# Keys and values of five past blocks by seven block products instead of eight, in a transformer layer on eight cores

## The chip, the cores and the metric

One Trainium2 chip, all eight NeuronCores, one launch. A core owns 256 of the 2048 tokens and computes for itself all that its tokens need; the cores exchange nothing. The metric is the device time in microseconds of the slowest core.

## The reference

One layer over x of 2048 tokens x 1024 features, float32. h = RMSNorm(x); proj = h w_in gives seven parts of 512 columns: attention queries Q, keys K, values V, and for a gated recurrence RQ, F (forget), I (values), GATE. Differential attention has 4 heads with two softmax maps each, masked by chunks of 64 tokens; q and k are normalised in groups of 64. The recurrence, S = diag(f) S + (1 - f) v^T, o = S^T q, has 4 heads of width 128. Both results go through w_out and a residual sum, then through a SwiGLU feed-forward of width 2816. Every token attends to, and the recurrence runs over, all tokens before it, so each core needs K, V, F and I of all earlier tokens. A core's input is laid out as eight blocks of 256 tokens: block 0 its own, blocks 1 to 7 the past in reverse order.

## The kernel before, in words

Every float32 operand is split into a high part (fp32r) and a low part (the rest); a product is three fp32r matmuls, high x high, high x low, low x high. ScalarE (ACT) makes high parts by copying, VectorE (DVE) low parts by subtracting. All engines run lists written out in order by hand, joined by semaphores; there is no scheduler. SyncE (SP) issues the DMAs, in order.

Three stages share SBUF and PSUM:
- **Projection** (`project_own_and_keys`, L108). 38 units; a unit is one 128-token tile against 512 columns, 8 slabs of 128 features x 3 = 24 matmuls of 512 columns into one PSUM bank (L573 to L575). The order is K and V of blocks 0 and 1, Q, then K, V of block 2, RQ, K, V of block 3, GATE, K, V of blocks 4 to 7 (L122 to L127). Weights and x arrive as 512 KB pieces in a ring (L144 to L155); `split_high` (L328) and `split_low` (L415) split them. Each block's squares are summed on ACT, folded on GpSimd (POOL, L314 to L319), summed over features by a matmul with ones (`sum_squares`, L532), and become 1/rms for scaling. `finish` (L363 on ACT, L455 on DVE) takes a unit out of PSUM: V is scaled and stored; K and Q are squared, summed by heads, scaled (L461 to L466), turned by PE (`turn_norm`, L542) two units later, split again (`norm_high` L353, `norm_low` L445) and stored to HBM as `keys` and `queries` (L269). Four banks take turns. The F weights are split after GATE, the I weights at the last units, block 0's x stays in SBUF to the end.
- **Mixing** (`mix_tokens`, L679). Eight rounds of 16 slots. A slot is a quarter of an F or I unit of one block (`quarter`, L1203: 12 matmuls of 256 columns, L1220 to L1222, or 6 of 512, L1227 to L1229), and besides it scores of one attention unit (`score`, L1233, from key banks of 512 tokens loaded by `load_keys`, L821), turned weights (L1272), weights x values (L1288) and states (L1298). In round 0 scores stand at slots 2 to 9, first four key banks of one map, then four of the other. DVE masks each bank and takes its maximum (L1099), ACT exponentiates 2048 keys at once (L982), DVE combines both maps (L1120). The first turning stands at slot 13.
- **Feed-forward** (`feed_forward`, L1408): w_out, gate, up and down in 74 pieces of 512 KB, split like the others.

SP's order at the end of the projection is: masks, queries of head 0, two values stores, the last keys' four stores, three key loads, two values stores, a key load (L853 to L870).

Of the kernel before, what the change touches and what calls it, by code (L numbers as in the profile page):

```python
# [6 lines left out]
P = 128  # L7
D = 1024
SEQ = 2048
# [3 lines left out]
TT = TB // P  # L13
# [94 lines left out]
def project_own_and_keys(nc, block, s, sems, x_t, x_first, w_in, lambdas, mid, rstd_bc, own_hi, own_lo,  # L108
                         x_hi0, x_lo0, w_a, w_b, mixed):
# [8 lines left out]
    PRODS = 4  # L118
    NORM_LAG = 2
    STORE_LAG = NORM_LAG + 1  # L120

    units = [(g, b, i) for g in (K, V) for b in range(2) for i in range(TT)] + [(Q, 0, i) for i in range(2)]  # L122
    for b in range(2, BLOCKS - 2):
        units += [(g, b, i) for g in (K, V) for i in range(TT)]
        units += [({2: RQ, 3: GATE}[b], 0, i) for i in range(2)] if b in (2, 3) else []

    units += [(g, b, i) for g in (K, V) for b in range(BLOCKS - 2, BLOCKS) for i in range(TT)]  # L127
    N = len(units)
    first = [units.index((K, b, 0)) for b in range(BLOCKS)]
    last_unit = {}  # L130
    for n, (g, b, i) in enumerate(units):
        last_unit[g] = n
        if g in (K, V):
            last_unit["x", b] = n

    def weights(g, quarters=range(4)):
        return [("w", g, k) for k in quarters]

    def tokens(b):
        return [("x", b, k) for k in range(2)]  # L140


    pieces_at = {n: [] for n in range(-1, N + 3)}
    pieces_at[-1] = tokens(0)[:1] + weights(K, (0, 1)) + tokens(0)[1:] + weights(K, (2, 3))  # L144
    pieces_at[0] = tokens(1)
    pieces_at[1] = weights(V, (0, 1))
    pieces_at[2] = weights(V, (2, 3))
    for n, g in ((4, Q), (last_unit[Q] + 1, RQ), (last_unit[RQ] + 1, GATE), (last_unit[GATE] + 1, G_F)):
        pieces_at[n] += weights(g, (0, 1))
        pieces_at[n + 1] += weights(g, (2, 3))  # L150
    for b in range(2, BLOCKS):
        pieces_at[first[b] - 3] += tokens(b)
    pieces_at[N - 3] += weights(G_I, (0, 1))
    pieces_at[N - 2] += weights(G_I, (2, 3))
# [10 lines left out]
    with ExitStack() as ctx:  # L165
# [45 lines left out]
        def buffer_of(g):  # L211
            return w_a if g in (K, G_I) else w_v if g == V else w_b

        def x_buffer(b):
            return 0 if b == 0 else 1 + (b - 1) % 2
# [1785 lines left out]
```

## Time and profile before

| what | value |
|---|---|
| median of 2 runs | 761.67 us (748.96 and 774.38) |
| profiled execution | 750.86 us |
| its span, first to last instruction | 749.1 us |
| PE busy | 723.9 us, 4388 matmuls |
| DVE busy | 397.0 us |
| ACT busy | 351.3 us |
| POOL busy | 101.6 us |
| DMA | 116.21 MB, mean 155 GB/s |

The profiled execution is one execution; all spans and durations come from it. PE's busy time counts a matmul from its start to its modelled end, and matmuls overlap; the distance between starts is the pace. An engine's wait tells what released it, not whether the wait delayed the end.

### The profile page before, as it was taken

The page shows a single profiled execution, that of the slowest core. Times are in us where ns is not written, and L with a number is a line of the kernel's source. Part 1 is how long each engine was busy: PE and PEld are TensorE (multiplying, and loading weights), DVE is VectorE, ACT ScalarE, POOL GpSimd, SP SyncE. Part 2 cuts the span into 40 slices and gives each one's busy share as a digit, 9 for nine tenths or more (in the row PEclk, how much of TensorE's full clock was granted, in tenths as well). Part 3 has the DMA queues.
Part 4 walks back from the last instruction along what each step waited for, and adds up shares of the span by engine and source line. Part 5 has one row for each costly group of instructions (what it writes and reads, how often), then busy time and mean ns, then how long its engine had stood idle before and what let it go on. Part 6 is the DMA issues. An engine that isn't in the chain of part 4 may idle for free.

```text
span 749.1 us, 11125 instructions; the slowest of 8 cores (738.2 to 749.1 us)
## 1 busy us (share of the span) xinstructions
PE 723.9 (97%) x4388; PEld 623.2 (83%) x4388; DVE 397.0 (53%) x613; ACT 351.3 (47%) x479; POOL 101.6 (14%) x94
## 2 busy tenths in 40 slices
PE   3998999999999899999999999999999999999998
PEld 3886898888888888888898989898888888888886
DVE  4663736374254345363737282634785656576541
ACT  5644645554424254352616262635756434355430
POOL 3200220232300970010302020000100000000000
PEclk9999999999999999999999999999999999999999
DMA  8476568556096747342624253353784465663901
GB/s 241 148 165 155 141 140 225 113 170 141 11 230 168 190 157 193 105 158 68 187 71 156 74 180 95 131 180 130 243 249 146 155 216 174 203 204 126 310 1 56
DMA packets 67731, 116.21 MB, mean 155 GB/s; under 512 B 5056, under 2 KB 32960, under 8 KB 67680
## 3 DMA queue, kind: packets, MB, share of 16 engines
q1 hardware_dynamic: 67632, 115.37, 53.0%
q8 instruction: 35, 0.57, 0.3%
q0 software_dynamic: 48, 0.13, 0.1%
q14 instruction: 16, 0.13, 0.1%
HBM read 99.76 MB, written 15.73 MB: 154 GB/s over the span
## 4 chain that ended last, share of the span: by engine, by line
PE 51%; DVE 2%; ACT 1%; issue 1%; ACTq 0%; DVEq 0%
PE ff_prod L1889 5%; PE ff_prod L1887 5%; PE ff_prod L1888 5%; PE ff_prod L1851 3%; PE ff_prod L1852 3%; PE ff_prod L1853 3%; PE mix_prod L1220 3%; PE mix_out L1288 3%; PE mix_prod L1221 3%; PE mix_prod L1222 3%; PE mix_prod L1227 2%; PE mix_prod L1229 2%; PE mix_prod L1228 2%; PE mix_state L1298 1%; PE mix_turned L1272 1%; PE mix_scores L1244 1%
## 5 line engine op out<-in xcount | busy, mean ns | idle before, releaser
L1652 DVE TENSOR_TENSOR ff_w_lo<-ff_raw,ff_w_hi 128x1024 fp32r<-128x1024 f32 x74 | 87.8, 1230 | 23.3 <-ACT ff_w_hi L1553 23.0
L1553 ACT ACTIVATE ff_w_hi<-ff_raw 128x1024 fp32r<-128x1024 f32 x74 | 73.4, 1052 | 21.9 <-PE ff_prod L1853 21.2
L1099 DVE CUSTOM_DVE_ANT_0 mix_expo<-mix_scores,mix_past_mask 128x512 f32<-128x512 f32 x48 | 33.1, 690 | 73.5 <-PE mix_scores L1245 73.5
L1887 PE MATMUL ff_prod<-ff_w_hi,ff_h_hi 128*128 128x512 f32 (+1 forms) x192 | 71.9, 374 | 0.0
L1889 PE MATMUL ff_prod<-ff_w_hi,ff_h_lo 128*128 128x512 f32 (+1 forms) x192 | 71.4, 372 | 0.0
L1888 PE MATMUL ff_prod<-ff_w_lo,ff_h_hi 128*128 128x512 f32 (+1 forms) x192 | 71.3, 371 | 0.0
L993 ACT ACTIVATE mix_wt<-mix_turned 128x512 f32<-128x512 f32 x32 | 19.2, 599 | 62.0 <-PE mix_turned L1272 61.7
L1889 PEld LDWEIGHTS ff_prod<-ff_w_hi,ff_h_lo 128*128 128x128 f32 x192 | 36.2, 188 | 6.4
L1888 PEld LDWEIGHTS ff_prod<-ff_w_lo,ff_h_hi 128*128 128x128 f32 x192 | 36.2, 189 | 6.1
L1887 PEld LDWEIGHTS ff_prod<-ff_w_hi,ff_h_hi 128*128 128x128 f32 x192 | 36.2, 188 | 6.1
L1099 DVE CUSTOM_DVE_ANT_0 mix_expo<-mix_scores,mix_own_mask 128x512 f32<-128x512 f32 x16 | 11.1, 691 | 51.8 <-PE mix_scores L1245 51.8
L1220 PE MATMUL mix_prod<-in_x_hi_own,in_w_b_hi 128*128 128x256 f32 x128 | 38.2, 298 | 0.0
L1220 PE MATMUL mix_prod<-in_x_hi_past,in_w_b_hi 128*128 128x256 f32 x128 | 37.9, 296 | 0.0
L1221 PE MATMUL mix_prod<-in_x_lo_own,in_w_b_hi 128*128 128x256 f32 x128 | 36.6, 286 | 0.0
L1222 PE MATMUL mix_prod<-in_x_hi_own,in_w_b_lo 128*128 128x256 f32 x128 | 36.6, 286 | 0.0
L1221 PE MATMUL mix_prod<-in_x_lo_past,in_w_b_hi 128*128 128x256 f32 x128 | 36.1, 282 | 0.0
L1222 PE MATMUL mix_prod<-in_x_hi_past,in_w_b_lo 128*128 128x256 f32 x128 | 36.1, 282 | 0.0
L982 ACT ACTIVATE mix_expo<-mix_expo,all_neg_max 128x2048 f32<-128x2048 f32 x16 | 32.1, 2007 | 4.8 <-DVE all_neg_max L1108 4.6
L1851 PE MATMUL ff_prod<-ff_w_hi,ff_f_hi 128*128 128x512 f32 x88 | 34.3, 390 | 0.0
L1853 PE MATMUL ff_prod<-ff_w_hi,ff_f_lo 128*128 128x512 f32 x88 | 34.2, 389 | 0.0
L1852 PE MATMUL ff_prod<-ff_w_lo,ff_f_hi 128*128 128x512 f32 x88 | 34.2, 389 | 0.0
L314 POOL TENSOR_TENSOR all_attended<-all_attended 128x512 f32<-128x512 f32 x8 | 12.6, 1573 | 153.5 <-ACT all_attended L326 153.5
(289 smaller groups left out, 1937.4 us busy)
## 6 DMA issues: line engine op xcount, KB each, us to landing
mix_keys<-keys SPq DMA_DIRECT2D x64, 256.0 KB, 4.8
proj_raw<-in_w_in SPq DMA_DIRECT2D x26, 512.0 KB, 8.1
ff_raw<-in_w_gate SPq DMA_DIRECT2D x22, 512.0 KB, 5.6
ff_raw<-in_w_up SPq DMA_DIRECT2D x22, 512.0 KB, 5.1
ff_raw<-in_w_down SPq DMA_DIRECT2D x22, 512.0 KB, 6.7
mix_v<-values SPq DMA_DIRECT2D x30, 256.0 KB, 4.1
proj_raw<-in_x_t SPq DMA_DIRECT2D x13, 512.0 KB, 7.3
keys<-proj_stage_hi SPq DMA_DIRECT2D x16, 256.0 KB, 3.9
```

The source lines that it names most:

```text
L1099: nc.vector.tensor_tensor_reduce(out=expo[:, m, n * BANK:(n + 1) * BANK], in0=scores[k % 2][:], in1=mask, scale=1.0, scalar=2 * MASKED, op ...
L1220: pe.matmul(dst, wh[:, c, feat], xh[:, c, :], start=c == 0, stop=False)
L1221: pe.matmul(dst, wh[:, c, feat], xl[:, c, :], start=False, stop=False)
L1222: last = pe.matmul(dst, wl[:, c, feat], xh[:, c, :], start=False, stop=c == KS - 1)
L1553: nc.scalar.activation(w_hi[i % SPLITS][:], raw[i % RING][:], ACT.Copy).then_inc(hi_made, 1)
L1652: nc.vector.tensor_tensor(w_lo[i % SPLITS][:], raw[i % RING][:], w_hi[i % SPLITS][:].bitcast(F32), ALU.subtract).then_inc(lo_made, 1)
L1851: pe.matmul(out[:], hi[:, k, tok], wh[:, cols], start=first, stop=False)
L1852: pe.matmul(out[:], hi[:, k, tok], wl[:, cols], start=False, stop=False)
L1853: last = pe.matmul(out[:], lo[:, k, tok], wh[:, cols], start=False, stop=final)
L1887: pe.matmul(out, h_hi[:, k + m, tok], wh[:, m, :], start=k + m == 0, stop=False)
L1888: pe.matmul(out, h_hi[:, k + m, tok], wl[:, m, :], start=False, stop=False)
L1889: last = pe.matmul(out, h_lo[:, k + m, tok], wh[:, m, :], start=False, stop=k + m == KS - 1)
```

## The change

For past blocks 3 to 7 a block's 256 x 1024 tokens times the 1024 x 1024 of K and V weights is treated as a 2 x 2 by 2 x 2 block product: two token tiles, two feature halves, K and V. Instead of eight half products (four units) seven are made, as in Strassen's method in Winograd's form, on sums and differences of x's and of the weights' blocks. A product is 4 slabs x 3 = 12 matmuls. Three weight blocks (the first K half, the second K half, the second V half) are used as they are, four combinations (t1 to t4) are made once, from K and V weights loaded a second time in pairs (`w_pair`, a new input that the host lays out). POOL makes four sums or differences of x per block (`combine_x`), ACT and DVE split seven operands per block (`a_high`, `a_low`), and DVE adds products to get K and V (`add_product`); the second of the K tiles and of the V tiles also accumulate in PSUM on an earlier product.

```
+    BANKS = {"p6": 4, "p7": 1, "p4": 1, "p5": 2, "p3": 2}
+    PRODUCTS = ("p1", "p6", "p7", "p5", "p2", "p4", "p3")
...
+    jobs = [(g, 0, i) for g in (K, Q, V, RQ, GATE) for i in range(2)]
+    OWN = len(jobs)
+    jobs += [(g, b, i) for b in range(1, PLAIN + 1) for g in (V, K) for i in range(TT)]
+    FIRST = len(jobs)
+    SEVEN = range(PLAIN + 1, BLOCKS)
+    jobs += [(p, b, 0) for b in SEVEN for p in PRODUCTS]
...
+    for n in range(job(4, 0), N):
+        step = max(n - 6, (21, 22, 22, 23, 23, 24, 25)[n - job(4, 0)] if n < job(5, 0) else 0)
+        works_at[step].append(("a", jobs[n][1], (n - FIRST) % NP))
+    SUMMED_AFTER = {10: 1, 14: 2, 17: 3, job(3, 5): 4, **{job(b - 1, 4): b for b in range(5, BLOCKS)}}
...
+    works_at[job(last, 1)] += [("w", G_F, 0), ("w", G_F, 1)]
+    works_at[job(last, 2)] += [("w", G_F, 2), ("w", G_F, 3)]
+    works_at[job(last, 3)] += [("again", 0), ("again", 1)]
+    works_at[job(last, 6)] += [("w", G_I, 0)]
+    works_at[N] += [("w", G_I, 1)]
+    works_at[N + 1] += [("w", G_I, 2), ("w", G_I, 3)]
...
+            step = max(step, gone - (gone > FIRST))
...
+                if step == 0:
...
+                    out = nc.gpsimd.tensor_tensor(s1_work, a21, a22, ALU.add)
...
+                    out = nc.gpsimd.tensor_tensor(s2_work, s1_work, a11, ALU.subtract)
...
+                    out = nc.gpsimd.tensor_tensor(a21, a11, a21, ALU.subtract)
...
+                    out = nc.gpsimd.tensor_tensor(a12, a12, s2_work, ALU.subtract)
...
+                nc.vector.tensor_tensor(lo, a_source(b, pos), hi.bitcast(F32), ALU.subtract).then_inc(a_lo, 1)
...
+                nc.vector.tensor_tensor(out, prod[bank_of(n)][:], kept, ALU.add).then_inc(added, 1)
+                dve.wait_ge(added, sum_of(b, p))
+                dve.sem_inc(prod_free[bank_of(n)], 1)
...
+                for k in range(HALF):
+                    pe.matmul(out[:], ah[:, k, :], bh[:, k, :], start=k == 0 and p in ("p1", "p6", "p7", "p5"), stop=False, skip_group_check=True)
+                    pe.matmul(out[:], ah[:, k, :], bl[:, k, :], start=False, stop=False, skip_group_check=True)
+                    last = pe.matmul(out[:], al[:, k, :], bh[:, k, :], start=False, stop=k == HALF - 1, skip_group_check=True)
```

So the job list is: own K, Q, V, RQ, GATE; V and K of blocks 1 and 2 as plain units; 35 products. A step n of each engine's list belongs to PE's job n. Squares of a block are taken in four quarter passes. Block 1's squares are summed after job 10, its first V tile. Block 0's x gives its place to operands and is loaded and split again (`again`) after the third product of block 7; the F weights take their place after its second, the I weights after its fourth product. A slot of the ring that block 7's x leaves is loaded one step sooner in SP's list than the step at which it is left (`gone > FIRST`).

In mixing, round 0 scores the first three key banks of both maps and then the fourth of both, and the last K norm and the last two I pieces come into its lists:

```
+    FIRST_SCORES = [(r, n) for r in range(2) for n in range(KEY_BANKS - 1)] + [(r, KEY_BANKS - 1) for r in range(2)]
...
+            sp.wait_ge(*before.t4_free)
+            for k in range(K_RING):
+                load_keys(k)
+            for store in before.store_last_values:
                 store(sp)
+            for k in range(K_RING, KEY_BANKS + 2):
+                load_keys(k)
             before.store_last_keys(sp)
-            sp.wait_ge(*before.splits)
-            for k in range(K_RING - 1):
+            for k in range(KEY_BANKS + 2, 2 * KEY_BANKS):
                 load_keys(k)
...
+                if b == 0:
+                    mask_scores(0, 0, 0)
+                    before.last_norm_low(dve)
+                    dve.wait_ge(*before.turned_free[1])
+                    nc.vector.memset(fill_bank[:], 0.0).then_inc(fill_cleared, 1)
+                    mask_scores(0, 0, 1)
+                    before.last_weights_low[0]()
+                    mask_scores(0, 0, 2)
+                    scale_gates(0, 0)
+                    mask_scores(0, 1, 0)
+                    before.last_weights_low[1]()
+                    dve.wait_ge(*before.splits)
+                    for n in range(1, KEY_BANKS - 1):
+                        mask_scores(0, 1, n)
+                    scale_gates(0, 1)
+                    for r in range(2):
+                        mask_scores(0, r, KEY_BANKS - 1)
+                        maximum(0, r)
+                    combine(0)
...
+                    if b == 0 and slot == 1:
+                        before.turn_last_norm(pe)
```

In the feed-forward, loads 4 to 7 move ahead of SP's waits for the end of mixing, and these waits get one more:

```
+            for i in range(4, RING):
+                load(i)
             sp.wait_ge(*before.masked)
             sp.wait_ge(*before.weighed)
+            sp.wait_ge(*before.states_added)
```

## Rows read from the trace of the kernel before

**Rows 1.** The page: span, and busy time of the engines.
```profile
span 749.1 us, 11125 instructions; the slowest of 8 cores (738.2 to 749.1 us)
...
PE 723.9 (97%) x4388; PEld 623.2 (83%) x4388; DVE 397.0 (53%) x613; ACT 351.3 (47%) x479; POOL 101.6 (14%) x94
```

**Rows 2.** PE's waits, whole run: who, for whom, us in total, times, longest.
```profile
PE proj_prod L573 <- DVE proj_x_lo L420: 2.9, 1, 2.9
PE mix_turned L1272 <- DVE mix_expo L1120: 2.7, 3, 1.0
PE mix_scores L1244 <- issue: 1.9, 1, 1.9
```

**Rows 3.** Timeline of PE, last V unit: start us, duration; six matmuls apart.
```profile
239.30 0.39 PE L573 MATMUL proj_prod<-proj_w_vhi,in_x_hi_past 128*128 128x512 f32 x1
...
240.67 0.39 PE L573 MATMUL proj_prod<-proj_w_vhi,in_x_hi_past 128*128 128x512 f32 x1
```

**Rows 4.** Stretches: length, busy PE, PEld, DVE, ACT, POOL, clock, DMA share, GB/s.
```profile
0.00:18.70 18.70, 7.12 (x22) 5.72 (x23) 8.55 (x13) 10.34 (x13) 6.77 (x12) 1.00 0.88 242
...
135.00:180.00 45.00, 45.00 (x208) 37.17 (x207) 19.79 (x27) 21.40 (x33) 10.71 (x10) 1.00 0.60 144
```

**Rows 5.** Groups of instructions: busy us, mean ns, idle before.
```profile
L426 DVE SCALAR_TENSOR_TENSOR in_w_b_lo<-proj_raw,in_w_b_hi 128x512 fp32r<-128x512 f32 x32 | 22.3, 739 | 3.7 <-ACT in_w_b_hi L343 2.5
...
L343 ACT ACTIVATE in_w_b_hi<-proj_raw 128x512 fp32r<-128x512 f32 x32 | 20.5, 711 | 1.1 <-DMA proj_raw<-in_w_in 0.9
...
L443 DVE RECIPROCAL in_rstd_bc<-proj_rms_bc 128x256 f32<-128x256 f32 x8 | 14.0, 1753 | 1.2
...
L450 DVE SCALAR_TENSOR_TENSOR proj_stage_lo<-proj_turned,proj_qk_gs,proj_stage_hi 128x512 fp32r<-128x512 f32 x18 | 13.4, 745 | 33.8 <-ACT proj_stage_hi L360 33.2
...
L466 DVE SCALAR_TENSOR_TENSOR proj_norm<-proj_prod,all_rstd,proj_head_rrms 128x512 f32<-128x512 f32 x9 | 6.8, 751 | 0.3
...
L1771 DVE TENSOR_TENSOR ff_h_lo<-ff_gained,ff_h_hi 128x512 fp32r<-128x512 f32 x4 | 2.6, 687 | 0.3 <-ACT ff_h_hi L1623 0.2
```

**Rows 6.** Three lines: duration ns min/median/max, first and last start us.
```profile
L420 DVE TENSOR_TENSOR in_x_lo_past<-proj_raw,in_x_hi_past x6: 1225/1226/2086, 104.7 to 195.9; 128x1024 fp32r<-128x1024 f32 x6
...
L314 POOL TENSOR_TENSOR all_attended<-all_attended x8: 1293/1517/2229, 7.3 to 201.5; 128x512 f32<-128x512 f32 x8
...
L319 POOL TENSOR_TENSOR all_attended<-all_attended,all_score x8: 732/738/1069, 17.2 to 205.8; 128x256 f32<-128x256 f32 x8
```

**Rows 7.** Timeline of PE at the start of mixing; three matmuls between rows of L1220.
```profile
242.08 0.28 PE L1220 MATMUL mix_prod<-in_x_hi_own,in_w_b_hi 128*128 128x256 f32 x1
...
242.43 0.28 PE L1220 MATMUL mix_prod<-in_x_hi_own,in_w_b_hi 128*128 128x256 f32 x1
...
247.75 0.47 PE L1244 MATMUL mix_scores<-mix_keys,mix_q_hl 128*128 128x512 f32 x1 [1.92 <-issue]
...
249.01 0.41 PE L1220 MATMUL mix_prod<-in_x_hi_own,in_w_b_hi 128*128 128x256 f32 x1
...
249.66 0.41 PE L1220 MATMUL mix_prod<-in_x_hi_own,in_w_b_hi 128*128 128x256 f32 x1
```

**Rows 8.** Key transfers: SP's issue ns min/median/max; the page's issues with KB, us to landing.
```profile
L269 SPq DMA_DIRECT2D keys<-proj_stage_hi x16: 586/598/987, 45.7 to 235.4; - x16
L269 SPq DMA_DIRECT2D keys<-proj_stage_lo x16: 864/1057/1501, 47.0 to 237.8; - x16
...
mix_keys<-keys SPq DMA_DIRECT2D x64, 256.0 KB, 4.8
...
keys<-proj_stage_hi SPq DMA_DIRECT2D x16, 256.0 KB, 3.9
```

**Rows 9.** Timeline of the first attention unit's softmax on ACT and DVE.
```profile
259.74 1.28 ACT L982 ACT_TABLE_LOAD   x1
...
261.04 2.01 ACT L982 ACTIVATE mix_expo<-mix_expo,all_neg_max 128x2048 f32<-128x2048 f32 x1
...
266.94 2.35 DVE L1120 SCALAR_TENSOR_TENSOR mix_expo<-mix_expo,all_ratio 128x2048 f32<-128x2048 f32 x1
```

More of the change, by code:

```diff
@@ new lines, in project_own_and_keys @@
+    order = [p for w in works for p in pieces_of(w)]
+    releases = [p for w in works for p in released_after(w)]
+    plain = [w for w in works if w[0] in ("x", "w", "again")]
+    pairs = [w for w in works if w[0] == "pair"]
+    released_at, released_by = {}, {}
+    for n in range(-1, N + 2):
+        for w in works_at[n]:
+            for piece in released_after(w):
+                released_at[piece], released_by[piece] = n + (w[0] == "a"), w
+    usable_until = {RING: 3, RING + 1: 7, RING + 2: 5, RING + 3: job(3, 5) - 1}
@@ new lines, in project_own_and_keys @@
+    slots = [[] for _ in range(2 * RING)]
+    loads_at = {n: [] for n in range(-1, N + 2)}
+    step = -1
+    for piece in order:
+        first = min(k for k, w in enumerate(works) if piece in pieces_of(w))
+        gone = [works.index(released_by[s[-1]]) if s else -1 for s in slots]
+        free = [r for r in range(2 * RING) if released_at[piece] <= usable_until.get(r, N + 1) and gone[r] < first]
+        taken = min(free, key=lambda r: gone[r])
+        if slots[taken]:
+            gone = released_at[slots[taken][-1]]
+            step = max(step, gone - (gone > FIRST))
+        slots[taken].append(piece)
+        loads_at[step].append(piece)
@@ new lines, in plain_target, with x_part, a_source @@
+        def plain_target(work):
+            if work[0] == "w":
+                return weight_target(work[1], work[2])
+            tiles, half = (own, work[2]) if work[0] == "x" and work[1] != 1 else (other, work[-1])
+            part = slice(half * SX, (half + 1) * SX)
+            return tiles[0][:, part], tiles[1][:, part]
+        def x_part(b, tile, half):
+            return raw_of(("x", b, half))[:, :, tile * P:(tile + 1) * P]
+        def a_source(b, pos):
+            return {"p1": x_part(b, 0, 0), "p6": s2_work, "p2": x_part(b, 0, 1), "p7": x_part(b, 1, 0), "p5": s1_work,
+                    "p4": x_part(b, 1, 1), "p3": x_part(b, 0, 1)}[PRODUCTS[pos]]
@@ new lines, in pair_high @@
+            def pair_high(work):
+                k = work[1]
+                b11 = pair_parts(work)[0]
+                for half in range(2):
+                    wait_landed(act, work + (half,))
+                nc.scalar.activation(b11, b11, ACT.Copy, scale=g_col[:, k:k + 1]).then_inc(pair_scaled, 1)
+                act.wait_ge(unit_done, OWN)
+                for n, (src, hi, lo) in enumerate(pair_targets(work)):
+                    act.wait_ge(pair_sum, 3 * k + n + 1)
+                    nc.scalar.activation(hi, src, ACT.Copy).then_inc(pair_hi, 1)
@@ L1292, in add_state @@
             def add_state(b, t):
+                if b == 1 and t == 0:
+                    pe.wait_ge(*before.turned_free[0])
                 pe.wait_ge(values_made, b * TT + t + 1)
```

1002 lines of the change are left out of this document (637 added, 365 removed).

## The prediction

> **What bounds the kernel now.** The page comes first: TensorE (PE) is busy for 723.9 of 749.1 us [rows 1]. That share counts overlapping instructions, so the list of PE's waits is read next: apart from the start only three entries are above 1 us, 2.9, 2.7 and 1.9 [rows 2]. PE hardly ever waits; only fewer columns through PE, or these few waits, can shorten the run. The pace is read from the timeline: six 512-column matmuls take 240.67 - 239.30 = 1.37 us, 0.228 each [rows 3]. For VectorE (DVE) and ScalarE (ACT) the table by stretch matters: in 45 us of past-block projection DVE is busy 19.8 and ACT 21.4 [rows 4]. They have room, which the change spends.
>
> **Terms of the sum.** The profiled execution took 750.86 us (span 749.1). It stands 11 below the median of the two runs shown, which lie 25 apart; the sum is made against 750.86.
>
> *Fewer matmuls.* A past block costs 4 units x 24 = 96 matmuls; seven products of 12 are 84. Five blocks: 60 fewer, 60 x 0.228 = **-13.7** [rows 3]. Transposes and sums of squares keep their number. Own and plain units keep theirs.
>
> *The front.* Own K, Q, V, RQ, GATE now follow each other, so each 10.9 us of PE (48 matmuls) needs 2.1 MB of weights, 192 GB/s, where before one set served two blocks. The first 18.7 us moved 242 GB/s [rows 4], so the feed suffices with little over. Splitting a 512 KB piece costs ACT 2 x 0.71 and DVE 2 x 0.74 [rows 5]: four pieces take DVE 5.9 of 10.9 us. Stepping through both lists I find PE late by 0.3 and 0.2 at two transposes of own keys and queries, and 0.6 at block 2's x, whose split now stands behind a pair of weight combinations. The old 2.9 at L573 [rows 2] goes, since other blocks' x is prepared further ahead. Block 1's sums of squares go one tile later, behind PE work that needs no root yet: nothing, and if its roots are late, the 5 banks take one more tile. Net **-1.8**; ends -2.9 and +10 (the feed at half the rate of its best stretch, below).
>
> *The product blocks.* Per block DVE does 7 low parts x 0.69, 5 sums and 2 reduces, as wide and put at the same 0.69, two norms' scalings and low parts (0.75 each) and a row reciprocal of 1.75 [rows 5]: 4.8 + 4.8 + 3.0 + 1.8 = 14.4, with small ones about 15, against 84 x 0.228 = 19.2 of PE and the transposes. ACT has 7 high parts, 4 squares, 5 copies or squares, 2 high parts of norms at about 0.7: 12.6. The operands come six products ahead, so they hide. Banks are next written three products (8.2 us) after their first product, so the sums hide too. Tightest is the second norm: its scaling stands behind the reciprocal and reaches the transpose with about 0.7 us to spare. I take **+1.0** for the five blocks; ends 0 and +11.5 (rival B).
>
> *The last block and the first mixing slots.* Before, the forget weights were split in mid-stage and only the I weights near the end. Now all eight pieces and block 0's x, loaded a second time, must be split after the second product of block 7 frees their places; DVE takes them in order with the sums that free PE's banks. Clock from that product's end (0): forget pieces 0 and 1 with a norm's low part and the second sum end at 5.9 on DVE, pieces 2 and 3, a low part and the third sum at 10.4. PE wants that bank for the sixth product at 8.7: +1.7. The second x (2 x 1.23 [rows 6]) and the fourth sum end at 13.6: +0.4 for the seventh product. The next-to-last keys are scaled at 17.5, PE wants to turn them at 16.4: +1.1. One I piece, reduce, the last sum and scale end at 22.4, where PE stands ready at 20.8 after two mixing slots (12 x 0.117 each [rows 7]): +1.6. Another I piece, a low part, cleared tiles and one masking put the last low part at 29.0. SP then issues four key stores (0.60, 0.60, 1.06, 1.06 us), which land some 4 us after issue, and only then loads the key bank that holds block 7, 4.8 us more [rows 8]: 41.5. The scores of that bank were moved to slots 8 and 9; PE reaches slot 8's at 37.1: +4.4. Smaller waits for masking and the last I piece: +1.3. Both maxima now come at the end, so two exponentials (table 1.28, then 2 x 2.0 and reads) and the combination (2.35, after two small ones) follow [rows 9]: 52, against 49 on PE: +3.0. Sum 13.5. The boundary of before lost 1.9 at L1244 and 0.7 of the 2.7 at L1272 [rows 2]; after the 1.9, 256-column matmuls went at 0.217 instead of 0.117 for 12 instructions [rows 7], at the lower of two clock levels (1.2 instead of 2.4 GHz): 1.2, in all 3.8. I let the longest new wait cost the same 1.2 once more. Net 13.5 + 1.2 - 3.8 = **+10.9**; ends -3.8 (all covered) and +14.
>
> On queues: the last block's loads are issued one step sooner on SP, ahead of a values store; that store is two products early, and costs nothing. SP then holds the last norms' stores between loads of I pieces; this is in the 41.5. POOL's masks start when the last I piece is split, about 18 us later against PE; they are wanted in block 2 of mixing, and hide.
>
> *Feed-forward.* Four weight loads come before the wait for mixing's end, x2's after the last state: its PE waits are not among the larger ones of [rows 2]. Nothing.
>
> **Sum:** -13.7 - 1.8 + 1.0 + 10.9 = -3.6; 750.86 - 3.6 = **747 us**, own range 740 to 754.
>
> **A port that two engines share.** The 1024-wide low part takes 1.23 at the median and 2.09 at worst, POOL's 512-wide sum 1.29 to 2.23 [rows 6]: both stretch at times. The Trainium skill (SBUF — State Buffer, Who interferes with whom) says that a VectorE instruction with two SBUF inputs contends with a GpSimd one that reads SBUF, and the second waits for the whole of the first. By the rows' medians the low parts cost nothing extra, by that rule most of those that meet POOL would be long, as in rival B.
>
> **Rivals.**
> A. *The end is covered.* DVE and ACT run ahead by enough that the sums free their banks in time and the last keys arrive by slot 8. For it: the first score of the last bank comes at slot 8, not 5, and block 7 prepares no successor, so DVE has no operands to split there. Against it: the walk above needs 29 us of DVE before the last keys, and PE offers 31 to slot 8 for that and 12 us of stores and loads. Time: -13.7 - 2.9 + 1.1 - 3.8 + 2 = -17.3: 733.5. Chance 0.23.
> B. *DVE becomes the bound in the product blocks (slower).* Place: the low parts beside POOL's folds and subtractions. POOL works on 7 half-wide passes (0.74) and 4 full ones (1.29) a block, 10.3 us [rows 6]. Price: the long end, 2.09 - 1.23 = 0.86 [rows 6], for each of 7: 15 + 6 = 21, with some 2.3 of waiting for ACT 23.3 a block. It decides as soon as this passes PE's 21 (19.2 and under 2 for transposes and sums): +2.3 a block, 11.5 in all, and POOL, delayed as much, holds ACT's squares: up to twice. 747 + 11.5 - 1 (already counted) = 758, up to 769. Against it: the median is undisturbed. Chance 0.12.
> C. *The front starves.* If the own weights come at the 144 GB/s of the later stretch [rows 4], each 2 MB takes 14.6 instead of 10.9; four such: +14 less what is read ahead (4 MB), some +8: 755. Against it: the first stretch had 242. Chance 0.10.
> That the change does less work than it says is excluded by its loops.
>
> **Numbers.** Forecast 0.55, A 0.23, B 0.12, C 0.10. Range 731 to 760: all of the forecast, A's centre and low side, C, half of B. 2% is 15 us, about what a measurement can tell from no change; faster means below 735.8: most of A and a tail of the forecast, 0.24. Slower means above 765.9: part of B, 0.06. Within: 0.70.
>
> **What would show it.** 60 fewer 512-column matmuls at an unchanged 0.228. PE's list of waits: product lines waiting for DVE sums in block 7 by 1 to 2 us, a wait of 3 to 5 us at the scores of the last key bank, one of about 3 at the first turned weights; no wait above 1 us in blocks 3 to 6. If those last are long and low parts' maximum is near their mean, B holds; if PE waits for split weights before 70 us, C; if the boundary shows under 5 us of waits, A. A lower granted clock outside the boundary would make all of it wrong.

## The result, and the profile after

The changed kernel is slower: median 783.2 us of 11 runs against 751.1 us of 10 of the kernel before, ratio 1.036 (95% interval 1.031 to 1.0405). The medians include executions in which the cores of one die ran some per cent longer at a lower granted clock; this ratio and every one below is of the undisturbed executions alone. The forecast was 747 us, with a range of 731 to 760. The profiled execution took 772.4 us, span 770.7, against 750.9 and 749.1, so the traces show +21.6 us of it.

The page of the changed kernel, span and engines, and the granted clock of TensorE in 40 slices of 19.3 us, in tenths:

```profile
span 770.7 us, 11413 instructions; the slowest of 8 cores (763.6 to 770.7 us)
...
PE 717.5 (93%) x4328; PEld 614.7 (80%) x4328; DVE 457.5 (59%) x693; ACT 376.0 (49%) x544; POOL 139.8 (18%) x134
...
PEclk9999979999999799999999999999999999999999
```

Against [rows 1] PE has the promised 60 matmuls fewer, and DVE is busy 60 us more, POOL 38 more. Slices 5 and 13 (counted from 0) show a clock below full in mid-run. PE's list of waits (us in total, times, longest) has new entries, where [rows 2] had three above 1 us:

```profile
PE proj_prod L897 <- DVE in_x_lo_mine L696: 7.7, 1, 7.7
PE mix_scores L1664 <- DMA mix_q_lh<-queries: 6.9, 1, 6.9
PE proj_turned L431 <- DVE all_state L770: 6.6, 3, 4.5
PE mix_scores L1664 <- DMA mix_keys<-keys: 4.6, 2, 3.2
PE mix_turned L1692 <- DVE mix_expo L1523: 4.0, 3, 1.5
PE proj_prod L968 <- DVEq L753: 3.0, 2, 2.3
PE proj_turned L431 <- DVE proj_norm L770: 2.0, 3, 0.9
```

Where in the run: the first turned weights are at 290.56 instead of 269.35 us, +21.2 of the +21.6. So all of it lies in the projection and round 0 of mixing. I add up PE's timeline to that point, over waits of 0.25 us and more after the first matmul:

| us up to the first turned weights | before | after | difference |
|---|---|---|---|
| matmuls left out, 60 x 0.228 | | | -13.7 |
| waits of PE | 5.6 | 33.3 | +27.7 |
| matmuls' pace beyond 0.228 (512 columns) or 0.115 (256) each | 7.6 | 14.7 | +7.1 |
| rest (transposes and sums, short waits, start) | | | +0.1 |
| sum | | | +21.2 |

The third line is for the most part the granted clock: 6.4 of the 14.7 us stand right behind the three longest waits, and before 1.7 of the 7.6 behind the one wait at 247.75 [rows 7]. Stretches of PE (length, busy, clock, DMA share, GB/s) behind the three longest waits, which end at 108.57, 165.62 and 262.51, and one in between for comparison:

```profile
108.57:114.82 6.25, 6.25 (x19) 0.55 0.56 209
114.82:121.07 6.25, 6.25 (x31) 1.00 0.28 88
165.62:168.66 3.04, 3.04 (x9) 0.50 0.06 18
262.51:267.77 5.26, 5.26 (x21) 0.50 0.36 98
```

At 0.50 to 0.55 of full speed the engine runs at its lower level (1.2 instead of 2.4 GHz); matmuls of 512 columns start 0.43 us apart in the first stretch, and 0.23 in the next. Each of the three came out of a wait of 4.5 to 7.7 us. The Trainium skill (TensorE: Matmul & The Clock Gate, HAM oscillation — how this bites in real kernels) tells of a matmul kernel in which waits for data throttle the array again and the work behind each wait starts cold; the trace agrees, with the three stretches above.

The three long waits, each read from what the engine that ends it did before. **108.57, 7.70 us:** PE wants the low part (L696) of the second half of block 2's x. DVE on the timeline (start, duration, in brackets idle time and releaser):

```profile
99.09 3.78 DVE L723 SCALAR_TENSOR_TENSOR proj_raw<-proj_raw 128x512 f32<-128x512 f32 x3 [1.91 <-ACT proj_raw L582]
102.80 0.68 DVE L727 TENSOR_TENSOR in_w_a_lo<-proj_raw,in_w_a_lo 128x512 fp32r<-128x512 f32 x1
...
104.96 0.69 DVE L758 TENSOR_REDUCE proj_head_sum<-proj_norm 128x8 f32<-128x512 f32 x1 [0.27 <-DVE proj_t L727]
...
106.32 0.75 DVE L770 SCALAR_TENSOR_TENSOR proj_norm<-proj_prod,all_rstd,proj_head_rrms 128x512 f32<-128x512 f32 x1
107.30 1.23 DVE L696 TENSOR_TENSOR in_x_lo_mine<-proj_raw,in_x_hi_mine 128x1024 fp32r<-128x1024 f32 x1 [0.22 <-DVE proj_norm L770]
```

ACT in the same stretch:

```profile
103.44 0.67 ACT L621 ACTIVATE proj_norm<-proj_prod,all_rstd 128x512 f32<-128x512 f32 x1
105.67 0.30 ACT L597 ACTIVATE proj_head_rms<-proj_head_sum,all_eps 128x8 f32<-128x8 f32 x1 [1.56 <-DVE proj_head_sum L758]
105.88 1.04 ACT L556 ACTIVATE in_x_hi_mine<-proj_raw 128x1024 fp32r<-128x1024 f32 x1
```

DVE works through weight pair 2 (three combinations in 3.78 us, waiting 1.91 for ACT ahead of them; three low parts), then reduces and scales a key norm of block 1; ACT's high part of the wanted x stands behind its part of the same chain and starts at 105.88. Neither engine is full; each stands in its list behind work that waits for the other.

**165.62, 4.47 us:** PE wants to turn block 3's second keys. ACT on the timeline:

```profile
159.63 0.63 ACT L543 ACTIVATE all_attended<-proj_raw 128x512 f32<-128x512 f32 x1 [2.32 <-DMA proj_raw<-in_x_t]
...
161.05 0.25 ACT L604 ACTIVATE proj_rms<-proj_sums,all_eps 128x2 f32<-128x2 f32 x1
162.25 0.30 ACT L597 ACTIVATE proj_head_rms<-proj_head_sum,all_eps 128x8 f32<-128x8 f32 x1 [0.95 <-DVE proj_head_sum L758]
```

DVE behind it:

```profile
162.96 1.75 DVE L746 RECIPROCAL in_rstd_bc<-proj_rms_bc 128x256 f32<-128x256 f32 x1
...
164.81 0.75 DVE L770 SCALAR_TENSOR_TENSOR all_state<-all_gate,all_rstd,proj_head_rrms 128x512 f32<-128x512 f32 x1
```

ACT waits 2.32 us for block 5's x, to square it, ahead of block 4's roots and the key norm's root (162.25); DVE puts the row reciprocal of 1.75 ahead of the scaling.

**262.51, 6.86 us:** the first score wants the queries. SP's issues in the changed kernel:

```profile
240.28 1.25 SPq L402 DMA_DIRECT2D keys<-proj_stage_hi  x2
241.57 2.22 SPq L402 DMA_DIRECT2D keys<-proj_stage_lo  x2
...
245.74 0.98 SPq L1253 DMA_DIRECT2D mix_own_mask<-in_key_mask  x2
246.76 0.43 SPq L1254 DMA_DIRECT2D mix_past_mask<-in_key_mask  x1
249.97 0.33 SPq L1230 DMA_DIRECT2D mix_q_hl<-queries  x1
250.34 4.25 SPq L1232 DMA_DIRECT2D mix_q_lh<-queries  x2
254.63 2.38 SPq L1227 DMA_DIRECT2D mix_keys<-keys  x4
```

The same two loads in the kernel before:

```profile
231.91 1.38 SPq L835 DMA_DIRECT2D mix_q_lh<-queries  x2
```

The queries' loads stand behind 1 MB of masks and a wait for the keys of block 6 to land (to 249.97), and the issue of two of them then takes 4.25 us; they land 8.2 us after issue, where before they took 6.8. Before, they were issued 16 us ahead of the first score (247.75 [rows 7]); now they are issued when PE is about to want them.

### The profile page after: what moved, and what is told of

The parts are those of the page before. It is cut to its first block, busy times and chain, and to the rows that moved or that the text cites. A ratio compares the mean times of both kernels' runs of the same rounds, so it can differ in the third digit from the quotient of the medians.

```text
span 770.7 us, 11413 instructions; the slowest of 8 cores (763.6 to 770.7 us)
## 1 busy us (share of the span) xinstructions
PE 717.5 (93%) x4328; PEld 614.7 (80%) x4328; DVE 457.5 (59%) x693; ACT 376.0 (49%) x544; POOL 139.8 (18%) x134
## 4 chain that ended last, share of the span: by engine, by line
PE 49%; DVE 2%; ACT 1%; issue 1%; ACTq 0%; DVEq 0%
PE ff_prod L2317 5%; PE ff_prod L2315 5%; PE ff_prod L2316 5%; PE ff_prod L2279 3%; PE ff_prod L2280 3%; PE ff_prod L2281 3%; PE mix_prod L1640 3%; PE mix_out L1708 3%; PE mix_prod L1641 2%; PE mix_prod L1642 2%; PE mix_prod L1647 2%; PE mix_prod L1649 2%; PE mix_prod L1648 2%; PE mix_state L1720 1%; PE mix_turned L1692 1%; PE mix_scores L1664 1%
## 5 line engine op out<-in xcount | busy, mean ns | idle before, releaser
L1981 ACT ACTIVATE ff_w_hi<-ff_raw 128x1024 fp32r<-128x1024 f32 x74 | 73.4, 1053 | 21.9 <-PE ff_prod L2281 21.2
L1640 PE MATMUL mix_prod<-in_x_hi_other,in_w_b_hi 128*128 128x256 f32 x128 | 38.5, 301 | 0.0
L1640 PE MATMUL mix_prod<-in_x_hi_mine,in_w_b_hi 128*128 128x256 f32 x128 | 37.8, 295 | 0.0
L1664 PE MATMUL mix_scores<-mix_keys,mix_q_hl 128*128 128x512 f32 x64 | 26.2, 410 | 11.4 <-DMA mix_q_lh<-queries 6.9
L1641 PE MATMUL mix_prod<-in_x_lo_other,in_w_b_hi 128*128 128x256 f32 x128 | 36.8, 287 | 0.0
L1642 PE MATMUL mix_prod<-in_x_hi_other,in_w_b_lo 128*128 128x256 f32 x128 | 36.7, 287 | 0.0
L1642 PE MATMUL mix_prod<-in_x_hi_mine,in_w_b_lo 128*128 128x256 f32 x128 | 36.1, 282 | 0.0
L1641 PE MATMUL mix_prod<-in_x_lo_mine,in_w_b_hi 128*128 128x256 f32 x128 | 36.1, 282 | 0.0
```

The source lines that it names most:

```text
L1640: pe.matmul(dst, wh[:, c, feat], xh[:, c, :], start=c == 0, stop=False)
L1641: pe.matmul(dst, wh[:, c, feat], xl[:, c, :], start=False, stop=False)
L1642: last = pe.matmul(dst, wl[:, c, feat], xh[:, c, :], start=False, stop=c == KS - 1)
L1981: nc.scalar.activation(w_hi[i % SPLITS][:], raw[i % RING][:], ACT.Copy).then_inc(hi_made, 1)
```

## The experiments

Every kernel below starts from the changed one. The table gives each trace's first block product, first mixing matmul and first turned weights in us, on the slowest core unless another is named, and the ratio to the kernel before with its interval.

| run | first product | first mixing | first turned | ratio |
|---|---|---|---|---|
| before | | 241.4 | 269.4 | 1 |
| changed | 133.0 | 249.0 | 290.6 | 1.036 (1.031 to 1.0405) |
| x2_first | 133.0 | 250.7 | 293.1 | 1.034 (1.029 to 1.040) |
| sq5_later | 133.2 | 249.4 | 294.0 | 1.032 (1.0255 to 1.038) |
| queries_first | 133.1 | 251.7 | 294.6 | 1.034 (1.026 to 1.041) |
| all_three | 133.2 | 250.6 | 292.0 | 1.0305 (1.026 to 1.035) |
| pairs_light | 124.1 | 244.2 | 286.2 | one run |
| pair_sub_dve | 131.9 | 249.9 | 292.3 | 1.032 (1.025 to 1.039) |
| loads_later | 133.5 | 252.3 | 298.1 | 1.034 (1.0265 to 1.041) |
| one_bank, core 3 | 134.7 | 251.6 | 291.9 | 1.034 (1.027 to 1.041) |
| no_combos, core 1 | 130.8 | 248.8 | 292.1 | one run |
| reordered | 124.6 | 248.8 | 288.5 | 1.023 (1.017 to 1.029) |
| reordered_end | 127.5 | 247.4 | 287.7 | none |
| reordered_all | 123.8 | 242.1 | 279.4 | 1.016 (1.014 to 1.018) |
| reordered_more | 122.0 | 242.9 | 280.3 | 1.019 (1.013 to 1.0245) |

**Each wait alone, and together.**

```
x2_first
-    works_at[12] = [("x", 2, 0), ("pair", 2)]
-    works_at[13] = [("x", 2, 1), ("pair", 3)]
+    works_at[12] = [("x", 2, 0), ("x", 2, 1)]
+    works_at[13] = [("pair", 2), ("pair", 3)]
```


> The changed kernel with both halves of block 2's x split ahead of weight pair 2 instead of around it. Theory (order of the in-order lists): the 7.70 us for which TensorE waited at 108.57 for the low part of x's second half go, because that half no longer stands behind the pair's chain on ScalarE and VectorE and behind the first key norm of block 1; the half-clock stretch behind the wait (108.57 to 114.82, some 2 us) goes with it. Span of the slowest core 770.7 - 8 to -10 = 761 to 763, time 1.3% under the changed kernel. Rival (too much split work beside blocks 1 and 2, whatever its order): the wait comes back before the first or third product of block 3, which need the pairs, and the span falls by less than 3 us.

The wait at 108 falls from 7.70 to 0.33, and the first product starts at 133.0 as it did. PE's list for this run:

```profile
PE proj_turned L431 <- DVE all_state L770: 9.3, 4, 5.2
...
PE proj_sums L882 <- POOL proj_folded_sq L484: 6.2, 3, 4.9
```

The new entries are 1.91 at 120.22 (block 1's second key norm, now behind the pairs) and 4.94 at 131.28 (block 3's sums of squares). The rival holds for the time; the theory is right about what held the x.

```
sq5_later
-            works_at[job(b - 2, 5) + j + (b == 5)] += [("sq", b, j)] ...
+            works_at[job(b - 2, 5) + j + 2 * (b == 5)] += [("sq", b, j)] ...
```


> The changed kernel with the four squarings of block 5's x one step later, so that ScalarE doesn't wait for that load ahead of block 3's second key norm. Theory (order): the 4.47 us wait at 165.62 goes and 0.5 us of half clock with it, span 770.7 - 5 = 766. Rival (the load of block 5 itself is late): the wait only moves to the next instruction that needs that x, some 2 to 4 us come back in block 4 before its sums or before block 5's first product, and the span falls by 1 to 2 us.

The 4.47 fall to 2.17 at 164.63, and 2.24 come up at 175.73, before block 5's sums: the rival's picture. The 2.17 are the same on all eight cores within 0.02, where the changed kernel had 3.5 to 5.4: the part that went, and varied, was ACT's wait for the load.

```
queries_first
             sp.wait_ge(*before.b21_free)
+            sp.wait_ge(*before.most_keys_stored)
+            load_queries(0)
...
-            sp.wait_ge(*before.most_keys_stored)
-            load_queries(0)
...
-    done.most_keys_stored = (norm_stored, 16 * 4 * (len(norm_jobs) // TT - 1))
+    done.most_keys_stored = (norm_stored, 16 * 4 * (len(norm_jobs) // TT - 2))
```


> The changed kernel with the first head's queries loaded ahead of the masks, and that load waiting for the keys of block 5 instead of block 6 to be stored. Theory (SP's order): the queries are issued at 246 instead of 250 and land ahead of the first keys, which are issued at 250 to 251 instead of 254.6; the 6.85 us wait at 262.51 falls to 2 to 3 us, set by the keys, and the half-clock stretch behind it shortens by about 1 us; span 770.7 - 5 = 766. Rival (the DMA engines are full there, so the order only decides what is late): the keys land no sooner than before, and the span falls by less than 2 us.

The first score waits 6.96 (the list names no releaser). SP issued the queries at 248.19, right behind the last weights' loads, and the first key load 4.6 us behind those, where it was 8.9. But the four key loads' issues took 6.6 us instead of 2.4, and the first score came 17.2 us behind the weights' loads, where it was 16.8. The rival holds.

> The three edits together. Theory (three separate waits, each with its half-clock stretch): the gains add up, 10 + 5 + 5 = 20 us, span about 751, level with the kernel before within 0.5% (which ran 749.1 in its profile). Rival (one shared cause, too little time on the other engines beside 60 fewer matmuls): what one wait loses another takes up, the gain stays under 10 us and the kernel stays 2 to 3% slower than before.

The ratio is 1.0305, some 0.5% under the changed kernel, inside both intervals: the rival's outcome. The waits at 108 and 165 are 0.36 and 1.70 in this run, but 1.91, 3.37 and 2.22 stand at 120, 131 and 175, and the first product is still at 133.2.

**What sets the first product: the pairs' work, or its place.**

```
pairs_light (on x2_first)
-                    nc.vector.scalar_tensor_tensor(out=out, in0=out, scalar=scalar, ...).then_inc(pair_sum, 1)
+                    dve.sem_inc(pair_sum, 1)
```


> The kernel with block 2's x first, and with the three combinations of each weight pair left out on VectorE (12 instructions of 0.75 to 1.9 us, 3.47 us a pair; the split, the subtraction on GpSimd and all matmuls stay). Its products then use weights that aren't combined. Theory (the handoffs of the pairs among ScalarE, VectorE and GpSimd set when block 3's squares and first products can start, so moving x only moved the wait from 108 to 131): without the combinations the pairs are done some 10 us sooner, the waits at 120 and 131 (1.9 and 4.9 us) go, and the first product starts at 124 to 126 instead of 133.0. Rival (block 3's squares wait for something else, its load or the folds on GpSimd): the first product still starts at 131 to 133.

The first product starts at 124.1 and the waits at 120 and 131 are gone, as the theory has it. Of the 8.9 us gained there, 6.9 are left at the first turned weights against `x2_first` and 4.3 against the changed kernel; 6.03 stand at 160.01, for block 3's second keys.

```
reordered (on all_three)
-    works_at[13] = [("pair", 2), ("pair", 3)]
-    works_at[14] = [("sq", 3, 0), ("sq", 3, 1), ("pre", 3)]
...
+    works_at[13] = [("pair", 2)]
+    works_at[14] = [("pair", 3)]
+    works_at[15] = [("sq", 3, 0), ("sq", 3, 1), ("pre", 3), ("a", 3, 0)]
...
-    SUMMED_AFTER = {10: 1, 14: 2, 17: 3, job(3, 5): 4, ...}
+    SUMMED_AFTER = {10: 1, 14: 2, 19: 3, job(3, 5): 4, job(4, 5): 5, ...}
...
             for k in range(K_RING):
                 load_keys(k)
+            sp.dma_start(past_mask[:], key_mask[:, BANK:SEQ]).then_inc(mask_in, 16)
```


> The three edits of before and four more: pair 3 a step later and block 3's squares behind it, block 3's sums two products later, block 5's sums one product later and the long reciprocals a step later, the past mask's load behind the first four key loads. Theory (each wait is a place in an in-order list, and there is room between the lists): the waits at 120 and 131 (1.9 + 3.4 us in the run with three edits) and at 164 and 175 (1.7 + 2.2) fall below 2 us in all, the one at 262.5 falls from 5.3 to 2 to 3, with 4 to 5 us of half clock less; span 770 - 12 = 757 to 760. Rival (VectorE, ScalarE and GpSimd have no time left beside blocks 1 to 4): the first product still starts at 131 or later or the waits come back in block 3, and the span stays above 765.

With every instruction still there, the first product starts at 124.6. So a change of place alone moves it as far as leaving the combinations out does. But from there to the first mixing matmul it now takes 124.3 us instead of 116.0: waits of 2.93, 2.99, 2.77 and 2.91 stand at 130, 148, 173 and 241. Most of the gain at the front is given back inside the blocks, and the span, 766.5, is the rival's.

**The shared port (rival B).**

```
pair_sub_dve
-                nc.gpsimd.tensor_tensor(third[k], b22, b11, ALU.subtract).then_inc(pair_sub, 1)
+                nc.vector.tensor_tensor(third[k], b22, b11, ALU.subtract).then_inc(pair_sub, 1)
```


> The changed kernel with the fourth subtraction of each weight pair on VectorE instead of GpSimd, after the third combination. Theory (the third combination takes 1.88 us instead of 0.75 because GpSimd's subtraction of 1.3 us runs beside it): the third combination falls to 0.75 us, VectorE's four instructions take 0.75 x 3 + 0.69 = 2.9 us a pair against 3.47, and the wait at 108.57 shrinks by 3 x 0.5 = 1 to 2 us of its 7.7. Rival (the third combination is slow by its operands, not by GpSimd): it stays 1.88 us, each pair takes 0.7 us longer, the wait at 108.57 grows to 9 or 10.

Eight of the twelve combinations (ns min/median/max) in the changed kernel:

```profile
L723 DVE SCALAR_TENSOR_TENSOR proj_raw<-proj_raw x8: 752/1480/1906, 82.0 to 113.1; 128x512 f32<-128x512 f32 x8
```

Without GpSimd's subtraction beside them:

```profile
L716 DVE SCALAR_TENSOR_TENSOR proj_raw<-proj_raw x8: 751/752/1112, 83.6 to 112.2; 128x512 f32<-128x512 f32 x8
```

The wait at 108 is 5.24 instead of 7.70, 2.5 us less where the theory had 1 to 2, so that much of it hangs on GpSimd's subtraction, by the collision or by the handoff to it; the first product starts 1.1 sooner, and nothing of that is left at the end.

```
no_combos
+                if b > SEVEN.start:
+                    pool.wait_ge(sq_made, 4 * b + (4 if step == 3 else 2))
+                    pool.sem_inc(combined_x, 1)
+                    return
```


> The changed kernel with GpSimd's four combinations of x left out in blocks 4 to 7 (16 instructions of 1.3 us and their in-place results; the squares' folds, the splits and all matmuls stay), so products of those blocks use x parts that aren't combined. Theory (the waits are places in ScalarE's and VectorE's lists behind x loads): the 7.70 us at 108.57 and the 6.85 us at 262.51 stay; the 4.47 us at 165.62, behind block 5's x load, falls by no more than 1.5 us; span 770 - 0 to -3. Rival (GpSimd beside VectorE slows VectorE, and that is the cost of the product blocks): the splits of 1.2 to 1.8 us fall to 0.7, the waits at 165 and at 241 to 249 (3.9 us) go, span -5 to -8.

Low parts in the product blocks (ns min/median/max) in the changed kernel:

```profile
L707 DVE TENSOR_TENSOR in_x_lo_mine<-proj_raw,in_x_lo_mine x10: 679/1219/1808, 145.4 to 228.9; 128x512 fp32r<-128x512 f32 x10
L707 DVE TENSOR_TENSOR in_x_hi_other<-proj_raw,in_x_hi_other x5: 691/1328/1456, 123.0 to 212.9; 128x512 fp32r<-128x512 f32 x5
```

The same in this one:

```profile
L711 DVE TENSOR_TENSOR in_x_lo_mine<-proj_raw,in_x_lo_mine x10: 678/689/1232, 146.5 to 230.5; 128x512 fp32r<-128x512 f32 x10
L711 DVE TENSOR_TENSOR in_x_hi_other<-proj_raw,in_x_hi_other x5: 691/691/693, 124.0 to 213.5; 128x512 fp32r<-128x512 f32 x5
```

The kernel ran once, and its time is left out. PE's waits on core 1 (clock 0.982), first in the changed kernel, then in this one:

```profile
PE proj_turned L431 <- DVE all_state L770: 7.3, 3, 5.4
PE mix_scores L1664 <- DMA mix_q_lh<-queries: 7.0, 1, 7.0
```


```profile
PE proj_turned L431 <- DVE all_state L774: 8.7, 3, 6.6
PE mix_scores L1668 <- DMA mix_q_lh<-queries: 7.8, 1, 7.8
PE proj_prod L901 <- DVE in_x_lo_mine L700: 7.7, 1, 7.7
```

So GpSimd does stretch VectorE's low parts, from 0.69 to 1.22 and 1.33 us at the median. The Trainium skill (SBUF — State Buffer, Who interferes with whom) has the shared port pair held by whichever of the two issues first, for its whole instruction; the longest combination, 1.91, is 1.15 above the shortest, within GpSimd's 1.30, and agrees. But with the low parts back at 0.69 the waits at 165 and 263 are 6.6 and 7.8, not less than the 5.4 and 7.0 of the changed kernel, and between 240 and 256 this core waits 2.28, 0.78, 0.85 and 1.41, where it waited 2.27, 0.35 and 1.42 in the changed kernel: the interference is not what makes these. On the 7.7 at 108 this run says nothing, as the combinations left out come later.

**Two other parts of the change, undone.**

```
loads_later
-            step = max(step, gone - (gone > FIRST))
+            step = max(step, gone)
```


> The changed kernel with the loads behind block 3's releases back at the step of the release instead of one step sooner. Theory (that part is small: a load waits for its slot's release either way, and a step is 2.7 us): block 5's x is issued at most 2.7 us later, the wait at 165.62 grows from 4.5 to 5 to 7 us, and the end is the same; span +1 to +3. Rival (the sooner loads stand in front of the stores of keys and values on SP and cost more than they give): the queries and the stores of block 6's keys go out 2 to 5 us sooner, the 6.85 us wait shrinks as much, span -2 to -4.

The ratio is the same within its interval. The wait at 165 is 5.84, and 4.3 to 6.1 over the cores, where the changed kernel had 3.5 to 5.4: somewhat longer, as the theory has it. The last key norm waits 5.51 before its turn at 260.87, 2.9 to 5.5 over the cores, where it was 1.4 on every core; neither forecast had that. The queries' wait is 6.01 here, and 2.5 to 6.5 over the cores against 4.8 to 7.3: shorter on most, as the rival has it, but the span doesn't fall.

```
one_bank
-        return BANKS.get(p, 3 * (b % 2))
+        return BANKS.get(p, 0)
```


> The changed kernel with the first product and the first keys of every past block in bank 0, instead of banks 0 and 3 by turns. Theory (the alternation is what keeps the first product of a block from waiting for the bank that block before's first keys are read from): the first keys' bank is read by the norm's scaling some 5 us after the fifth product, with two products (5.5 us) between, so the first product of blocks 4 to 7 waits 0 to 2 us each, span +0 to +8. Rival (bank dealing is itself a cost, by the order of reads on VectorE): the sums at block ends come sooner and the span falls by 2 or more.

Read on core 3: one wait of 3.33 at 159.37, the first product of block 4, for that bank; the later blocks wait under 0.3, and block 3's key norm 0.80 where this core had 3.49. No difference in time is seen. The alternation matters in one block, and there another wait took its place.

**How far order goes.**

```
reordered_end (on reordered)
-    works_at[14] = [("pair", 3)]
+    works_at[14] = [("pair", 3), ("pre0", 3)]
...
-                if n > FIRST and n - 1 in TURNED:
-                    norm_low(dve, TURNED[n - 1])
...
                 if 0 <= n < N:
                     finish(n)
+                if n > FIRST and n - 1 in TURNED:
+                    norm_low(dve, TURNED[n - 1])
...
+    works_at[job(last, 3)] += [("w", G_F, 2), ("w", G_F, 3)]
+    works_at[job(last, 4)] += [("again", 0), ("again", 1)]
```


> The reordered kernel (product blocks start at 124.5, three waits of 2.8 to 3.0 us in them, 17 us of waits and half clock between 240 and 300) with the first two combinations of block 3's x ahead of its squares on GpSimd, the keys' low parts behind the sums on VectorE, the second half of G_F's weights and the reloaded x a product later in the last block, and the second half of G_I's weights loaded behind the first four keys. Theory (places in in-order lists, and a DMA queue that is full at the end): the waits at 130.5, 173 and 240.7 (2.9, 2.8, 2.9) fall below 1 us each and the keys land 3 to 4 us sooner, so the first score starts at 250 to 253 instead of 259.4; span 766 - 8 to -12 = 754 to 758, 0.5 to 1.2% over the kernel before. Rival (the other engines are at their limit in blocks 3 to 7 and the DMA queue carries the same bytes either way): the waits come back within the next block or at the I gates' weights, and the span stays above 762.

It has no interval; the profiled execution took 767.2 us, its span 765.5 is on the rival's side. From the first product to mixing it takes 119.9 us, and the waits at 173 and 240.7 are 0.59 and 0.46, below 1 us as the theory has it; the one at 130.5 is 1.82, at 132.28. New are 4.04 at 246.60, a key norm behind the reloaded x, and 3.80 at 263.52: VectorE's first masking starts at 262.68 after 4.17 us idle, and ahead of it stands a wait for all masks, the last of which was issued at 251.60, behind the weights.

```
reordered_all (on reordered_end)
                 if 0 <= n < N:
                     finish(n)
...
+                for work in works_at[n] if n >= job(last, 3) else ():
+                    plain_low(work)
...
+    works_at[job(last, 4)] += [("again", 0)]
+    works_at[job(last, 5)] += [("again", 1)]
```


> The reordered kernel with its end mended, and the pairs' fourth subtraction on VectorE: in the last block the remaining G_F weights and the reloaded x stand behind the sums of their step on ScalarE and VectorE, the reloaded x's halves a step apart, and the past mask is loaded ahead of the late G_I weights. Theory (order): the first product starts at 123 to 125 (127.5 in the last run), the key norm's wait of 4.0 us before the last block's turn falls below 2, the first scores' wait of 3.8 us for the mask falls below 2; span 765 - 5 to -8 = 757 to 760, 1.0 to 1.5% over the kernel before. Rival (VectorE, 15 to 18 of 20 us busy in blocks 3 to 6, is the bound there and any order leaves as much): waits of 3 us stay in block 3 or 4, the span stays at 763 or more.

This run also moves the pairs' four subtractions from GpSimd to VectorE, so it is not order alone. Ratio 1.016, below the changed kernel's interval: about half of the loss is back. The span, 760.8, is 1 us over the theory's range, and a wait of 3.15 stays in block 3, as the rival had it. Mixing starts at 242.1, 7 us sooner than in the changed kernel and level with the kernel before, which had 13.7 us more of matmuls ahead of it. PE's waits:

```profile
PE proj_prod L977 <- issue: 6.4, 3, 3.2
PE proj_turned L432 <- DVE all_state L777: 4.6, 2, 3.8
...
PE proj_turned L432 <- DVE proj_norm L777: 4.3, 2, 3.7
PE proj_sums L891 <- POOL proj_folded_sq L488: 3.6, 3, 1.9
```

```
reordered_more (on reordered_all)
+    SUMMED_AFTER = {..., 20: 3, job(3, 5): 4, job(4, 6): 5, ...}
+    works_at[job(last, 5)] += [("again", 0), ("again", 1)]
+    works_at[N + 1] += [("w", G_I, q) for q in range(4)]
```


> The last reordered kernel with block 3's and block 5's sums one product later (with their long reciprocals), the reloaded x behind the second-last key norm's sum, G_F's first high parts a product sooner, and the G_I weights' splits all behind the last key norm. Theory (what is left is order): of the waits at 132.7 (1.05), 146.0 (3.16), 171.9 (1.94), 241.7 (3.71) and 249.0 (3.80), 13.7 us together, 8 or more go; span 761 - 6 to -9 = 752 to 755, 0.3 to 0.8% over the kernel before. Rival (VectorE's time is the limit: it is busy without a gap of 1 us from 225 to 243, and 80% in blocks 3 and 4): the two waits of the last keys' norms keep 5 us or more, or what they lose comes back before the first gates; span 758 or more.

```profile
PE proj_prod L974 <- issue: 6.7, 4, 2.6
PE mix_scores L1673 <- DVE all_bank_max L1509: 4.7, 2, 2.6
...
PE proj_turned L429 <- DVE proj_norm L774: 2.4, 1, 2.4
PE mix_prod L1656 <- DVE in_w_a_lo L691: 1.9, 1, 1.9
PE proj_prod L974 <- DVE in_x_lo_other L706: 1.8, 1, 1.8
```

The wait for the last keys (3.80) is gone and 2.36 of 3.71 is left before it, but 4.7 for the maxima (1.4 in the last run), 1.9 for the I weights' low parts and 1.8 for block 3's third product are new. Up to the first turned weights the waits fall by 3 us (26.0 to 23.0) and the matmuls' pace costs 4.7 more (10.4 to 15.1, by the measure of the table above): the granted clock falls to 0.50 behind four waits instead of one. The span is on the rival's side, and the two ratios' intervals overlap. VectorE has little room in these blocks: it is busy for 16.55 of 20 us in a stretch of the changed kernel in which PE doesn't wait (length, busy PE, PEld, DVE, ACT, POOL, clock, DMA share, GB/s):

```profile
185.00:205.00 20.00, 20.00 (x96) 16.68 (x95) 16.55 (x22) 10.90 (x22) 10.95 (x11) 1.00 0.42 132
```

That this limit sets the rest isn't shown: no run took work from VectorE in the reordered kernel.

## Why the prediction was wrong, step by step

Measured as the table above, up to the first turned weights, the sum is -13.7 + 7.4 (waits of the front) + 5.0 (waits in the product blocks) + 15.3 (waits from 240 on) + 7.1 (pace) + 0.1 = +21.2, where -13.7 - 1.8 + 1.0 + 10.9 + 0 = -3.6 was forecast.

- *Fewer matmuls, -13.7:* held. 4328 against 4388, and in the product blocks the pace away from waits is the old 0.228.
- *The front, -1.8:* this step failed, by the largest amount: +7.4. The old 2.94 went, as forecast. Small new waits were 0.57 and 0.73 at the own keys' and queries' transposes, walked as 0.3 and 0.2, and 0.72 and 0.64 that were not walked. "0.6 at block 2's x, whose split now stands behind a pair of weight combinations" was 7.70, on every core within 0.05. The walk had the place right and the price wrong: on the trace a pair is a relay of ACT, three combinations on DVE with POOL beside the last, ACT again, DVE again, and pair 2 and a key norm stood ahead of that x. `x2_first` shows that this place made the 7.70; `pairs_light` and `reordered` show that the relay set the first product as well: 124 instead of 133 with the combinations left out, or with pair 3, block 3's squares and their sum moved back.
- *The product blocks, +1.0:* the term was mis-sized: 0.54 + 4.47, all in block 3 and at block 4's start. The tightest step was named rightly ("its scaling stands behind the reciprocal"), but not that ACT would stand for a load of x ahead of it. Blocks 5 and 6 show no wait, as forecast, though DVE did more than the 15 us a block of the walk (16.55 in 20, with low parts at 1.22 and 1.33 instead of 0.69).
- *The last block, +10.9:* mis-sized too, 15.3. The waits for banks and turns were predicted 1.7, 0.4, 1.1 and 1.6, and measured 2.27, 0.77, 0.85 and 1.41. The scores of the last key bank were predicted 4.4 and measured 3.20 + 1.36, which is in part luck: by the walk's own clock (the end of block 7's second product, 230.25) PE stood there at 46.2 instead of 37.1 and the keys came at 49.4 instead of 41.5. The last keys' low part stands in DVE's list behind the first masking, so the late queries held both. The combination, +3.0, was 1.24 against 0.75 before. The queries' 6.86 were not in the walk: SP's order was followed for the last keys, not for what moved behind the masks and a wait for stored keys.
- *The slow clock:* put at zero net; the pace cost 7.1 more, 4.7 of it right behind the long waits, because waits of this length came three times and not once. "A lower granted clock outside the boundary" was named as what would make all of it wrong, and it came, at 108.57 and 165.62.
- *The rivals.* B had the right sign, and its collision was real (0.69 to 1.2 or 1.3 at the median). `no_combos` shows that it isn't the cause of the waits in and behind the product blocks; by `pair_sub_dve` some 2.5 of the 7.70 at the front hang on GpSimd's subtraction. C's place, the front, was right; its cause, starved weights, was not: in the changed kernel no wait of 0.25 us or more for split weights stands before 70 us, the first matmul's aside. A fell, with 18 us of waits at the boundary.
- *What would show it:* "no wait above 1 us in blocks 3 to 6" is what the trace refuted first. The sums in block 7 and the last key bank came about as listed; the 3 us at the first turned weights did not. No sign looked at the front for anything but weights.

A theory of my own fell too, that the three waits were separate and their gains add up. At the front and in block 3, taking one out moved the next up. The wait for the queries did not shorten by moving them ahead of the masks alone; what it takes there was not taken apart. `reordered_all` wins back about half of the loss. Whether order could win the rest, or VectorE's work sets it, stays open.

## What to carry to other kernels

Before matmuls are traded for vector work, walk each new operand through its handoffs from engine to engine, with the waits in between, up to the matmul that needs it; busy shares of 50 to 80% say little when three in-order lists hand work to one another. Judge an edit by when the next stage starts, not by whether the wait it aimed at is gone. Count behind every new wait of several us a stretch of matmuls at half pace.

## What the runs showed of the hardware

- In the changed kernel TensorE ran at 0.50 to 0.55 of its clock for 3.0 to 6.3 us behind waits of 4.5 to 7.7 us. Behind the 2.27 at 240.96 the pace stayed full, while behind the same 2.27 at 241.28 in `sq5_later` the granted clock fell to 0.50 for the 10 matmuls from 242.7 on.
- From 243 to 250 us the changed kernel's transfers moved 354 GB/s in the mean, and 205 in the 8 us behind that. There the issues of the two query loads took SP 0.6 and 3.6 us, where none of the eight of before took more than 0.84, and they landed 8.0 and 8.3 us after issue instead of 6.8. Why the issues stretch there stays open.
